# A decoder layer on one core: sample tokens of the residual products in column groups, first weights in four loads, head outputs scaled a head later

## The edit

Four things change. (1) In the residual products, the sample tokens' matmuls no longer add up in one place: chunk c of the sum goes to the partitions 32j to 32j+31 of a PSUM bank of its own, with j = c mod 4, in a turn right behind tile 0. ScalarE copies the four partial sums to SBUF (`quarter`), and behind tile 1 one matmul with a stationary matrix of four stacked identities (`fold`) adds the four. The order of tiles becomes 0, 1, 8, 2 to 7. (2) The first weights of every residual product and of every projection come in four DMAs with a semaphore each, and tile 0 waits for them one by one. (3) In `pb`, the scaling of head n-1's output stands between the maxima of head n+1 and the search's share in head n's turn. (4) The semaphores: the sixteen that gathers of the sample attention use are kept for good and no longer cleared, and the stages' semaphores since `wo` are cleared by POOL at the start of `ffn`.

```
@@ projection_stage
+                    if j == 0:
+                        for x, first in enumerate(w_first):
+                            sp.dma_start(w[:, 0, 2 * x:2 * x + 2, 0:c.width],
+                                         w_dram[2 * x * P:(2 * x + 2) * P, c.off:c.off + c.width]
+                                         .rearrange("(k p) n -> p k n", p=P)).then_inc(first, 16)
+                        return
...
+                        if s == 0 and c % 2 == 0:
+                            pe.wait_ge(w_first[c // 2], 16)
@@ prompt_differential_stage
+                def outputs(n):
+                    i, h = heads[n]
+                    if h == 0 and i >= 2:
+                        dve.wait_ge(tr_done, group0["M", i - 2] + 1)
+                    dve.wait_ge(o_rstd, n + 1)
+                    nc.vector.scalar_tensor_tensor(mix[:, i % 2, h * P:(h + 1) * P], M.PS[:, 6 + n % 2, 0:P],
+                                                   ors[:, n % 2:n % 2 + 1], M.gain_sub[:], ALU.mult,
+                                                   ALU.mult).then_inc(o_done, 1)
...
                     if n + 1 < N:
                         maxima(n + 1)
+                    if n:
+                        outputs(n - 1)
                     M.top.rounds(link, share)
-                    if h == 0 and i >= 2:
-                        dve.wait_ge(tr_done, group0["M", i - 2] + 1)
-                    dve.wait_ge(o_rstd, n + 1)
-                    nc.vector.scalar_tensor_tensor(mix[:, i % 2, h * P:(h + 1) * P], M.PS[:, 6 + n % 2, 0:P],
...
+                outputs(N - 1)
                 M.top.rounds(link, 1e6)
@@ residual_stage
-    steps = [(q, t) for q in range(D // ncol) for t in range(NT)]
+    tiles = [0, 1, NB] + list(range(2, NB))
+    steps = [(q, t) for q in range(D // ncol) for t in tiles]
...
+                    for x, first in enumerate(w_first):
+                        c0, c1 = first_at[x:x + 2]
+                        sp.dma_start(w[:, 0, c0:c1], rows[:, c0:c1]).then_inc(first, 16)
...
+                def quarters(q):
+                    if q >= 2:
+                        pe.wait_ge(q_read, q - 1)
+                    for c in range(kc):
+                        j = c % 4
+                        last = nc.tensor.matmul(M.PS[32 * j:32 * j + 32, 4 + q % 2, 0:ncol], lhs(c, NB),
+                                                w[:, q % 2, c, :], start=(c < 4), stop=(c + 4 >= kc))
+                    last.then_inc(q_mm, 1)
...
+                    if t == NB:
+                        pe.wait_ge(q_read, q + 1)
+                        if q == 0:
+                            pe.wait_ge(fold_ready, 3)
+                        last = nc.tensor.matmul(M.PS[0:NS, s % 4, 0:ncol], fold[:], quarter[:, q % 2, :],
+                                                start=True, stop=True)
...
+                    if t == 0:
+                        quarters(q)
+            @block.scalar
+            def _(act):
+                for q in range(D // ncol):
+                    act.wait_ge(q_mm, q + 1)
+                    if q >= 2:
+                        act.wait_ge(mm_done, (q - 2) * NT + tiles.index(NB) + 1)
+                    nc.scalar.copy(quarter[:, q % 2, :], M.PS[:, 4 + q % 2, 0:ncol]).then_inc(q_read, 1)
```

More of the change, by code:

```diff
@@ L458, in projection_stage @@
         w_loaded = [S.sem(f"w_loaded{i}") for i in range(2)]
+        w_first = [S.sem(f"w_first{i}") for i in range(4)]
         store_done = [S.store_sem(f"store_done{i}") for i in range(2)]
@@ L516, in _ @@
                     n = rows_of(t)
-                    if t == tiles[0]:
-                        pe.wait_ge(w_loaded[j % 2], 16 * (j // 2 + 1))
+                    if t == tiles[0] and j:
+                        pe.wait_ge(w_loaded[j % 2], 16 * ((j + 1) // 2))
                     if s >= 3:
@@ L1134, in _ @@
                         maxima(n + 1)
+                    if n:
+                        outputs(n - 1)
                     M.top.rounds(link, share)
-                    if h == 0 and i >= 2:
-                        dve.wait_ge(tr_done, group0["M", i - 2] + 1)
-                    dve.wait_ge(o_rstd, n + 1)
-                    nc.vector.scalar_tensor_tensor(mix[:, i % 2, h * P:(h + 1) * P], M.PS[:, 6 + n % 2, 0:P],
-                                                   ors[:, n % 2:n % 2 + 1], M.gain_sub[:], ALU.mult,
-                                                   ALU.mult).then_inc(o_done, 1)
+                outputs(N - 1)
                 M.top.rounds(link, 1e6)
@@ L1445, in sample_attention @@
     oss, oms, ors = (S.sb(n, [NS, 4]) for n in ("oss", "oms", "ors"))
-    loaded = [[S.sem(f"loaded{x}_{i}") for i in range(8)] for x in range(2)]
+    loaded = M.gathered
     (t_full, t_read, i_done, relu_done, sc_mm, sc_done, w_mm, w_ready, s_done, st_done, d_done, p_ready, a_ready,
@@ L1905, in residual_stage @@
         w = S.sb("w", [P, 2, kc, ncol])
+        fold = S.sb("fold", [P, NS])
+        quarter = S.sb("quarter", [P, 2, ncol])
         w_loaded = [S.sem(f"w_loaded{i}") for i in range(2)]
+        first_at = [kc * x // 4 for x in range(5)]
+        w_first = [S.sem(f"w_first{i}") for i in range(4)]
         mm_done, added, stored = S.sem("mm_done"), S.sem("added"), S.store_sem("stored")
+        q_mm, q_read, fold_ready = S.sem("q_mm"), S.sem("q_read"), S.sem("fold_ready")
         with nc.Block() as block:
@@ L1913, in load @@
                         sp.wait_ge(mm_done, (q - 1) * NT)
-                    sp.dma_start(w[:, q % 2], w_dram[:, q * ncol:(q + 1) * ncol].rearrange("(k p) n -> p k n", p=P)
-                                 ).then_inc(w_loaded[q % 2], 16)
+                    rows = w_dram[:, q * ncol:(q + 1) * ncol].rearrange("(k p) n -> p k n", p=P)
+                    if q:
+                        sp.dma_start(w[:, q % 2], rows).then_inc(w_loaded[q % 2], 16)
+                        return
+                    for x, first in enumerate(w_first):
+                        c0, c1 = first_at[x:x + 2]
+                        sp.dma_start(w[:, 0, c0:c1], rows[:, c0:c1]).then_inc(first, 16)
                 load(0)
@@ L1931, in _ @@
             def _(pe):
+                def quarters(q):
[6 more added lines that the diff above has]
+                    last.then_inc(q_mm, 1)
                 for s, (q, t) in enumerate(steps):
-                    n = rows_of(t)
@@ L1934, in _ @@
-                    if t == 0:
-                        pe.wait_ge(w_loaded[q % 2], 16 * (q // 2 + 1))
+                    if t == 0 and q:
+                        pe.wait_ge(w_loaded[q % 2], 16 * ((q + 1) // 2))
                     if s >= 4:
                         pe.wait_ge(added, s - 3)
-                    for c in range(kc):
-                        last = nc.tensor.matmul(M.PS[0:n, s % 4, 0:ncol], lhs(c, t), w[:, q % 2, c, :],
-                                                start=(c == 0), stop=(c == kc - 1))
@@ L1941, in _ @@
-                    last.then_inc(mm_done, 1)
+                    if t == NB:
[4 more added lines that the diff above has]
+                                                start=True, stop=True)
+                    else:
+                        for c in range(kc):
+                            if s == 0 and c in first_at:
+                                pe.wait_ge(w_first[first_at.index(c)], 16)
+                            last = nc.tensor.matmul(M.PS[:, s % 4, 0:ncol], lhs(c, t), w[:, q % 2, c, :],
+                                                    start=(c == 0), stop=(c == kc - 1))
@@ L1944, in _ @@
             def _(dve):
+                for j in range(1, 4):
+                    if j >= 2:
+                        dve.wait_ge(fold_ready, j - 1)
+                    nc.vector.tensor_tensor(fold[:], K("ident")[:, 0:NS] if j == 1 else fold[:],
+                                            K("ident")[:, NS * j:NS * (j + 1)], ALU.add).then_inc(fold_ready, 1)
                 for s, (q, t) in enumerate(steps):
@@ L2200, in ffn_stage @@
     LAST = SEQ - 2 * TW
+    before = len(Stage.ended)
     with ExitStack() as ctx:
@@ L2216, in ffn_stage, with _ @@
         stored = S.store_sem("stored")
+        done = Stage.ended[:before]
+        del Stage.ended[:before]
         G0, U0, ST, TL = 0, 3, 6, 7
         with nc.Block() as block:
+            @block.gpsimd
+            def _(pool):
+                for s in done:
+                    pool.sem_clear(s)
             @block.sync
@@ L2340, in build @@
         M.x_loaded = [ctx.enter_context(nc.semaphore(f"x_loaded{t}")) for t in range(NT)]
+        M.gathered = [[ctx.enter_context(nc.semaphore(f"gathered{x}_{i}")) for i in range(8)] for x in range(2)]
         M.mem_loaded = ctx.enter_context(nc.semaphore("mem_loaded"))
```

## What the kernel has to compute

```
[A | B] = groups of rmsnorm(x) @ w_in                       # 1024 x 2884 projection
h  = x + concat(DSA_A(xn), DiffAttn_B(xn)) @ w_out          # product "wo", 1024 x 1024
h2 = h + MemXAttn(rmsnorm(h), mem)                          # ends in @ w_mem_o, product "mo", 512 x 1024
y  = h2 + (silu(causal_dwconv3(xn Wg)) * (xn Wu)) @ Wd      # ends in @ w_down, product "dn", 2816 x 1024

def diff_core(q, k, v, ...):             # B: 4 heads, two softmaxes of each head
    p = softmax(where(causal, q k + bias, -inf))
    o = (p[:, :, 0] - lam * p[:, :, 1]) @ v
    return rmsnorm(o, subln_g) * (1.0 - lam_init)           # the scaling of a head's output
```

## Where the time went without the edit

| | |
|---|---|
| runs | 3045.41 us median of 3 (3045.2 to 3048.34) |
| profiled execution | 3044.75 us, its span from first to last instruction 3043.0 us |
| PE, PEld busy | 2609.5 us (86%), 1639.4 us (54%) |
| DVE, ACT, POOL busy | 1046.6 (34%), 652.6 (21%), 509.2 us (17%) |
| mean granted TensorE clock | 0.930 of full speed |

### Its profile

One profiled execution on the slowest core, in us unless ns is written; L12 is line 12 of the kernel. 1 busy time (PEld: TensorE's weight loads), 2 busy tenths in 40 slices (PEclk: granted clock), 3 DMA queues, 4 the chain that ended last, 5 costly groups with the idle time before them and its releaser, 6 DMA issues. The chain is left out here.

```text
span 3043.0 us, 31451 instructions
## 1 busy us (share of the span) xinstructions
PE 2609.5 (86%) x12337; PEld 1639.4 (54%) x12337; DVE 1046.6 (34%) x2264; ACT 652.6 (21%) x1595; POOL 509.2 (17%) x622
## 2 busy tenths in 40 slices
PE   3999987767777888788788697689999999989999
PEld 2644434543555555556533344346666666668887
DVE  4279976740455545523301223132121121100000
ACT  2221113434343434233300114111111011000000
POOL 1020221122454444544200110010000000000000
PEclk9999998987799989878889899999999999999999
DMA  3111000023887877544230201211111111021100
GB/s 110 63 53 67 29 26 10 1 96 124 273 294 253 276 250 266 173 133 134 71 113 14 97 0 49 90 30 35 36 41 35 35 40 36 21 86 51 51 13 13
DMA packets 144910, 273.02 MB, mean 90 GB/s; under 512 B 13473, under 2 KB 81242, under 8 KB 144730
## 3 DMA queue, kind: packets, MB, share of 16 engines
q0 software_dynamic: 49408, 176.19, 17.6%
q1 hardware_dynamic: 94156, 90.50, 9.0%
q10 hardware_dynamic: 1200, 4.33, 0.4%
HBM read 257.23 MB, written 13.61 MB: 89 GB/s over the span
## 5 line engine op out<-in xcount | busy, mean ns | idle before, releaser
L1939 PE MATMUL PS<-dn_w,H 128*128 128x256 f32 (+1 forms) x1584 | 345.4, 381 | 14.3 <-DMA dn_w<-w_down 14.3
L524 PE MATMUL PS<-X,XT 128*128 128x512 f32 (+5 forms) x864 | 330.0, 537 | 7.5 <-DMA X<-w_in 7.5
L1939 PEld LDWEIGHTS PS<-dn_w,H 128*128 128x128 f32 (+1 forms) x1584 | 287.7, 182 | 72.0 <-DMA dn_w<-w_down 14.8
L2256 PE MATMUL PS<-XT,ffn_wg 128*128 128x352 f32 x1056 | 322.4, 463 | 0.8 <-DMA ffn_wg<-w_gate 0.8
L2266 PE MATMUL PS<-XT,ffn_wu 128*128 128x352 f32 x1056 | 316.0, 459 | 0.0
L1697 ACT COPY X<-PS 128x512 f32<-128x512 f32 x352 | 198.4, 592 | 396.1 <-PE PS L1578 144.0
L2266 PEld LDWEIGHTS PS<-XT,ffn_wu 128*128 128x128 f32 x1056 | 200.6, 190 | 111.8
L2256 PEld LDWEIGHTS PS<-XT,ffn_wg 128*128 128x128 f32 x1056 | 198.1, 191 | 109.3 <-issue 5.8
L524 PEld LDWEIGHTS PS<-X,XT 128*128 128x128 f32 (+1 forms) x864 | 154.4, 183 | 167.8 <-issue 136.3
L1578 PE MATMUL PS<-ident_f,sa_kv 128*128 128x128 f32 x1024 | 168.5, 312 | 83.6 <-ACT X L1697 56.0
L1951 DVE TENSOR_TENSOR X<-PS,X 128x512 f32<-128x512 f32 (+3 forms) x72 | 40.1, 557 | 530.5 <-PE PS L1939 530.5
(11 more groups left out here) (333 smaller groups left out, 3129.1 us busy)
## 6 DMA issues: line engine op xcount, KB each, us to landing
ffn_wg<-w_gate SPq DMA_DIRECT2D x22, 512.0 KB, 3.8
ffn_wu<-w_up SPq DMA_DIRECT2D x22, 512.0 KB, 3.7
dn_w<-w_down SPq DMA_DIRECT2D x4, 2816.0 KB, 10.3
X<-w_in SPq DMA_DIRECT2D x4, 2048.0 KB, 7.8
X<-x_prompt ACTq DMA_DIRECT2D x8, 512.0 KB, 8.4
wo_w<-w_out SPq DMA_DIRECT2D x2, 2048.0 KB, 13.7
X<-x_prompt SPq DMA_DIRECT2D x8, 512.0 KB, 12.3
kv_w<-w_mem_kv SPq DMA_DIRECT2D x2, 2048.0 KB, 10.1
```

Source lines behind the costliest of these rows:

```text
L524: last = nc.tensor.matmul(M.PS[0:n, s % 3, 0:chunks[j].width], XT[:, c, t * P:t * P + n], w[:, j % 2, c, 0:chunks[j].width], start=(c == 0 ...
L1939: last = nc.tensor.matmul(M.PS[0:n, s % 4, 0:ncol], lhs(c, t), w[:, q % 2, c, :], start=(c == 0), stop=(c == kc - 1))
L2256: last = nc.tensor.matmul(M.PS[:, G0 + x, 0:TW], wg[:, f % 2, c, :], XT[:, c, x * TW:(x + 1) * TW], start=(c == 0), stop=(c == KC - 1))
```

## Expected

TensorE alone bounds `wo` and `dn`, a ring of waits `pb`. Gains of 18.6 (`pb`), 38.3 (groups) and 24.0 (loads) less 0.3 make 80.6 us off 3044.75, 2964.2; forecast 2965, 8-in-10 range 2952 to 2984.

## On the chip

The kernel now needs 2.7% less time.

The changed kernel takes 2968.78 us, the median of 10 runs (2955.72 to 2978.05), beside 3047.13 us for the kernel before in its 10 runs (3043.04 to 3057.72). The ratio is 0.9734, with a 95% interval of 0.971 to 0.9758. So their medians are compared by their ratios to it, and their stages by the profiles. The profiled execution took 2967.43 us with a span of 2965.6, which is 77.4 less than before. The forecast was 2965.

A forecast was written before the change was run, and what follows sets the result against it.

The forecast's parts named there:

- The stages that are TensorE alone: `wo` and `dn`: whatever leaves TensorE's list or starts it earlier comes off the time; column groups, with `mo`, give 38.3 us.
- The estimate of 2.6 us: `wo`, `mo`, `dn`: smaller gain if 16 more tiling switches drain TensorE, 0.16 us each, time 2968; taken as nothing.
- The early start: Starts of `in`, `wo`, `kv`, `mq`, `mo`, `dn`: first weights in four loads let TensorE start earlier, 24.0 us in all.
- TensorE's order would be late next: `pb`: exponentials, logits, bias, transposes then set the pace, so the gain is TensorE's wait, 18.6 us in 26 heads.
- the wait of 0.69 us: `pb`, one head: VectorE gives up 1.45 us, but only TensorE's 0.69 us ahead of the transposes reaches the ring.
- the ring: `pb`: neither TensorE nor VectorE is full in its 210 us, so engines waiting for each other in turn set the pace.
- VectorE's whole wait: Rival, `pb`: all of VectorE's wait comes off, 48 us in place of 18.6, time 2936; chance 0.04.
- The loads didn't land together: Rival, first weights: the four loads share engines and land together, so the 24 us are lost, time 2989; chance 0.06.
- The groups ran side by side: Rival, `wo`, `mo`, `dn`: column groups don't overlap, a gain of 38.3 us becomes a loss of 5.2, 3008; chance 0.03.
- The clock of the products: Rival, `wo`, `mo`, `dn`: granted clock falls to 0.82, costing 98 us, time 3062; chance 0.03.
- `pb` at half its gain: Rival, `pb`: the search's share ends late and maxima wait for the bias, half the gain or less, about 2978; chance 0.09.
- The fourth part: Semaphore clears ahead of `wo`, behind `pb` and in `ffn`: nothing taken, under 1 us either way; last store adds 0.3 us.

The follow-up runs named there:

- second profile of the changed kernel: The changed kernel run again with nothing altered, on the same chip as the version with twelve identity matmuls: 2976.54 us, 0.9727 of the kernel before.
- the undoing runs: Three runs, each the changed kernel with one part undone: sample tokens' column groups 3011.98 us, four first loads 3000.72 us, later scaling in `pb` 3004.46 us.

## Afterwards

### Why the prediction was right, and where not

**The stages that are TensorE alone** behaved as forecast: what left its list came off the time. Its busy time fell by 7.1 us in `wo`, 3.0 in `mo` and 24.6 in `dn`, together 34.7 where 38 was forecast. The groups cost 1.85 us for 16 matmuls of 512 columns (1513.58 to 1515.43 in `wo`; 1.74 forecast) and 2.72 for `dn`'s 44 (2.64), the adding 0.97 in `mo` (1918.50 to 1919.47; 0.86) and 0.55 in `dn` (0.44). That is about 0.1 us more each time. Timeline of the changed kernel, TensorE in `mo`:

```profile
1908.25 5.69 PE L1983 MATMUL PS<-mo_w,QTB 128*128 128x512 f32 x8 [3.55 <-DMA mo_w<-w_mem_o]
1913.87 1.07 PE L1964 MATMUL PS<-mo_w,QTB 128*32 128x512 f32 x8
1914.87 3.70 PE L1983 MATMUL PS<-mo_w,QTB 128*128 128x512 f32 x8
1918.50 1.04 PE L1977 MATMUL PS<-mo_quarter,mo_fold 128*32 128x512 f32 x2
1919.47 1.98 PE L1983 MATMUL PS<-mo_w,QTB 128*128 128x512 f32 x4
```

The forecast had it at nothing because of the earlier trace rows, and that was misread. It took the end of a matmul, which is modelled, where only the distance between two starts tells. Two places in the kernel before, the end of the burst in Rows 4 and the end of a sample tile of `wo`:

```profile
1104.29 0.40 PE L1598 MATMUL PS<-X,QBB 128*32 128x256 f32 x4
1104.62 0.55 PE L1225 MATMUL PS<-ident_f,X 128*128 128x128 f32 x3
1598.34 0.59 PE L1939 MATMUL PS<-wo_w,QTB 128*32 128x512 f32 x1
1598.87 1.55 PE L1939 MATMUL PS<-wo_w,QTA 128*128 128x512 f32 x3
```

From the last four matmuls in groups to the full-width one it is 0.33 us, where the fours ahead of them start 0.21 apart; from the sample tile's last matmul to the next tile's first it is 0.53, where neighbours are 0.43 apart. Going to 32 columns and back lengthens three such distances by 0.1 us each: the one into the 32 columns, the one out of them and the one behind it. The kernel before does so once per piece and the changed one twice, which is 2.4 us in eight pieces and not the nothing that was taken. The estimate of 2.6 us that the prediction worked out by the Trainium skill's rule of the drain (TensorEngine Tiling (Array Packing), Key Properties) is near it. That it is a drain isn't shown; no run here takes the switch away and leaves the rest. A second piece of the miss is a term: `dn`'s sample tile was taken as 38.7 / 4 = 9.68 us, its busy time with the last matmul's end, where neighbouring tiles there are 9.5 us apart. Piece by piece `dn` got 6.15 us shorter (a piece's stores begin 79.63 us after those of the piece before, from 2733.99 to 2813.62, where it was 85.78), not 6.6: the difference is the 0.3 us of the second change of width and the 0.15 of this term.

**The early start** was worth 20 to 22 us of the forecast 24.0 in the stages compared. DMA issues of the changed kernel (count, KB each, median us from issue to landing over the four), in three products:

```profile
wo_w<-w_out SPq DMA_DIRECT2D x4, 512.0 KB, 5.7
kv_w<-w_mem_kv SPq DMA_DIRECT2D x4, 512.0 KB, 5.3
mq_w<-w_mem_q SPq DMA_DIRECT2D x4, 512.0 KB, 5.4
```

The start of `wo` in its timeline:

```profile
1499.73 2.02 SPq L1942 DMA_DIRECT2D wo_w<-w_out  x4
1503.58 6.63 PE L1983 MATMUL PS<-wo_w,QTA 128*128 128x512 f32 x8 [8.83 <-DMA wo_w<-w_out]
```

The first of four lands like a load of its size, 3.85 us behind the issue in `wo` (3.8 forecast for 512 KB), 3.86 and 3.78 in `kv` and `mq`, 2.55 in `mo` (2.5), 4.07 in `dn` (4.1). Only `in` was later, 4.10 for 3.1, and between its two rows a straight line would have given 2.8. TensorE never waited for a later part. What the forecast had at nothing is that tile 0 itself was longer by 0.6 to 0.9 us in `wo`, `kv` and `mq`: the stretch at the lower clock isn't of one length. The runs with identity matmuls showed that it is the clock. And that was partly chance: from first issue to first result, the six products sum to 97.2, 98.2 and 99.6 us in the three profiles with one load and to 72.9 to 76.8 in the five with four, 23.1 less in the mean, which is nearly the forecast. The pair of profiles in the table has the smallest difference of all, 20.4.

**`pb`** was right in its mechanism and wrong in a size. The forecast said that TensorE's order would be late next, that the gain would therefore be TensorE's wait ahead of the transposes and not VectorE's, and the runs without bias bear both out: with TensorE's work cut, the changed kernel gained, and the kernel before took as long as ever in its heads at full clock. But the size, 18.6 us by the idle time of that row, fell short of 27.8 (27.2 by undoing the move). The step that failed took the wait of 0.69 us as the whole slack of a head. In the head shown the ring got shorter by 0.93: the transposes don't start when the bias ends but 0.16 us ahead of its modelled end (544.48 for 544.64), as matmuls overlap, and from there to the end of the exponentials it takes 3.27 us where it took 3.34.

The two profiles tell where the rest lies. Over the 31 distances from a head's exponentials to the next head's, the ring got 27.0 us shorter. TensorE's wait behind the bias is 18.6 of them, the overlap at the transposes 3.9, the way from there to the exponentials 1.3. The last 3.2 us are the clock, in two heads (counted from 0): from the exponentials' end to the bias's end heads 9 and 14 took 3.57 and 4.11 us before and 2.03 and 2.48 now. Windows over just these stretches, first the two of the kernel before, then the two of the changed one (granted clock third from the end):

```profile
498.16:501.73 3.57, 3.52 (x10) 2.07 (x11) 2.13 (x8) 0.32 (x2) 0.82 (x2) 0.54 0.00 0
525.87:529.98 4.11, 4.11 (x15) 2.15 (x15) 1.95 (x6) 0.95 (x3) 0.82 (x2) 0.65 0.00 0
488.25:490.28 2.03, 1.97 (x9) 1.07 (x10) 1.77 (x9) 0.33 (x3) 0.82 (x2) 1.00 0.00 0
510.36:512.84 2.48, 2.48 (x14) 1.40 (x13) 1.70 (x5) 0.92 (x4) 0.82 (x2) 1.00 0.00 0
```

The clock's part comes with the move: with it undone such heads are back (6, 8 and 10, with 3.38 to 3.84 us), and in the second profile of the changed kernel there is none among these. That it is TensorE's idle time that brings it about isn't shown; no run changes the clock alone.

**The rivals.** VectorE's whole wait (2936) didn't come off. The loads didn't land together. The groups ran side by side. The clock of the products didn't fall (TensorE's granted clock, third from the end): `dn` has 0.99 for 0.98 and `wo` 0.96 as before. Windows over the two stages in the changed kernel:

```profile
1500.00:1624.00 124.00, 119.52 (x292) 50.42 (x292) 12.81 (x20) 1.17 (x2) 0.00 (x0) 0.96 0.19 69
2638.06:2965.60 327.54, 320.76 (x1592) 274.40 (x1592) 15.82 (x39) 1.49 (x4) 0.00 (x0) 0.99 0.14 49
```

`pb` at half its gain was the likeliest of the rivals, and it erred on the wrong side. The profiled execution landed 3 us from the sum, and the median 4 us from the forecast, because a gain too low in `pb` (9 us) met gains too high elsewhere (8 us) and a slower `sa` (3 us); the middle was partly luck. By the undoing runs the composition is 34 us for the groups (38.3 forecast), 22 for the loads (24.0) and 27 for `pb` (18.6), together 83 beside the 77.4 of the profiles. The fourth part, the semaphores, was taken as nothing, and no run undoes it.

### What to carry to other kernels

Where engines wait for each other in a ring, price the removal of a wait on the engine through which the ring passes next, not on the one that waited, and add what matmuls overlap at their ends. Read the cost of a switch from the distance between two starts, not from a modelled end. A product whose stationary operand has 32 columns is worth folding into four column groups once it takes a visible share of a stage that is TensorE alone, and a first load is worth cutting so that its first part is small. When a stage starts behind a wait, look at the granted clock of its first microseconds: here keeping TensorE busy while it waited gave some 9 us more (0.3%), which the stages show better than the medians do.

### What the runs showed that was not expected

- Leaving work out made the kernel before slower: without the bias matmuls `pb` took 10.4 us more, at a granted clock of 0.74 for 0.89.
- The stretch at the lower clock at a stage's start varied: tile 0 of `kv` took 8.7, 9.6, 9.2 and 9.3 us in four executions, and 7.2 when TensorE had been kept busy. In `mq`, eight identity matmuls left tile 0 at 10.1 us, twelve brought it to 7.2. What decides it is open: an idle gap of 2.1 us lay behind the eight there, but `kv` kept its clock over one of 1.9.
- The stage of the sample attention takes between 868 and 890 us from one execution to the next, which is as much as the four loads are worth, and the memory attention of the sample 58.7 to 64.5. What makes it so wasn't looked into.
